# A two-layer diffusion trunk on eight cores: a longer lag in one attention, norm sums carried into the next phase, and smaller pieces at its ends

## The chip, the cores and the metric

The kernel runs as one program on the 8 cores of one Trainium2 chip. Each core computes its own share; nothing passes between cores. The time is device microseconds of the slowest core. The profile is that of one execution.

## The reference

Two groups of requests pass through one set of weights: prompts (`x_prompt`, 16 x 256 tokens of width 1024, bidirectional attention inside each sequence) and latents (`x_sample`, 2 x 2048 tokens, which also read 512 cached context keys).

```python
def trunk(x, cond, W, rope_e, rope_o, cache):
    for l in range(2):
        sh1, sc1, g1, sh2, sc2, g2 = modulation(cond, W['w_mod'][l], W['b_mod'][l])
        h = rmsnorm(x, W['g_mix_norm'][l]) * (1 + sc1) + sh1
        # l = 0: 8 heads with 2 kv heads beside 8 latent heads (low-rank q and kv), keys: all + context
        # l = 1: 16 heads, 2 kv heads, a learned sink; latents read a window of +-128 tokens + context
        o, own = (even_mixer if l == 0 else odd_mixer)(h, ...)
        x = x + g1 * o
        h = rmsnorm(x, W['g_ffn_norm'][l]) * (1 + sc2) + sh2
        x = x + g2 * conv_ffn(h, ...)   # silu(conv3(gate)) * val, width 2816, then down to 1024
    return rmsnorm(x, W['g_final']), states
```

`rmsnorm` divides by the root of the mean square over the 1024 channels.

## The kernel before, in words

Activations lie channels first: 8 blocks of 128 channels on the partitions, tokens along the free axis. A core owns 512 prompt tokens (two sequences) and 512 latent tokens with a halo of 130 on either side, in all 772, taken as chunks of 386 and 386 (in layer 1, as 514 in chunks of 257 and 257). Each engine executes its own list in the order of the program; semaphores tie the lists. There is no planner: `ring(n)` (line 306) hands out PSUM banks by one counter modulo n, `hold` (line 310) notes who must have freed a bank, and `room` makes TensorE wait for that.

**Norms** (lines 418 to 499). ScalarE squares each of the 8 blocks (`square_part`), TensorE adds the squares over the partitions with a matmul of ones into the norm's bank (`sum_part`), ScalarE makes Ln and Exp of it (`norm_rstd`). `norm_apply` multiplies block by block on VectorE (`tm`, three buffers) and adds gain and shift on ScalarE.

**Phases.** Prompt projections of layer 0; prompt attention; norm sums of two latent chunks and modulations 8 to 11 (`mods`, line 372); the prompt's output projection; latent keys, values and queries chunk by chunk (`latent_kv`, `latent_q`); expanded keys and values; latent attention of layer 0, 16 units of 20 tiles of 128 keys; output projection; FFN up and down over prompt and latents together; projections of layer 1; prompt attention; latent attention with a band mask, into which the prompt's output projection, norm and FFN up are filled tile by tile (`fill_pe`, `fill_act`, `fill_dve`); the prompt's FFN down in two parts around the latents' output projection; the latents' FFN; final norms.

**Attention** (`pair_attention`, line 778). A unit is two heads; for each key tile TensorE makes the scores of both into a pair of banks, ScalarE the exponentials (`pt`), and `lag` tiles later TensorE multiplies them with the values into the unit's accumulators. With `slots=3` the accumulators are banks 6 and 7 alone, and VectorE copies both out at a unit's end (`copy_out`, line 910). A column block of ones beside the values makes the softmax sums. With `recip_act` ScalarE forms the reciprocal as exp(-ln) (`fin`) and VectorE multiplies one unit later (`scale_out`); otherwise VectorE's `recip` does it.

**Residual phases** (`add_out`, line 1029). For each output block TensorE multiplies, VectorE adds to x (line 1049), ScalarE squares for the next norm, and TensorE takes up the square `lag` outputs later. The last `lag` sums come at the phase's end, before the next phase begins. It serves `project_out` (lag 2, 8 matmuls an output) and `ffn_down` (lag 1, 22 matmuls an output), in `ring(5)`.

## Time and profile before

| | |
|---|---|
| median of 3 runs | 1361.17 us (1360.04 to 1362.06) |
| the profiled execution | 1361.93 us |
| span of its slowest core (core 4) | 1360.9 us |
| spans of the other cores | 1353.5 to 1360.7 us |
| TensorE matmul busy | 1169.6 us, 86% |
| VectorE busy | 728.4 us, 54% |
| ScalarE busy | 772.8 us, 57% |
| GpSimd busy | 118.1 us, 9% |
| mean granted TensorE clock, core 4 | 0.937 of 2.4 GHz |
| layer-0 latent attention | from about 307 to 560 us |
| FFN of layer 0 | from about 590 to 883 us |
| layer-1 latent attention, with filled-in work | from about 979 to 1156 us |

How to read it: times count from the first instruction of core 4. PE is TensorE, PEld its weight loads, DVE VectorE, ACT ScalarE, POOL GpSimd, SP SyncE. A line number is that of the program, and can be that of a helper: L450 is every norm sum, L443 every square of a norm, L459 and L461 its Ln and Exp, L484 and L490 the two halves of a norm's application, L1049 every residual addition.

### The profile page before, as it was taken

To read this page: it belongs to the slowest core of one execution; us is meant where nothing else is said; L and a number is where in the kernel's file an instruction comes from. 1 tells how busy PE (TensorE), PEld (TensorE's weight loads), DVE (VectorE), ACT (ScalarE), POOL (GpSimd) and SP (SyncE) were. 2 spreads that over 40 slices of the span, in tenths; PEclk is the share of its full clock that TensorE was granted. 3 is DMA by queue.
4 is the path that set the end of the run, shared out by engine and by line. 5 is a ranking of instruction groups with operands and counts; after the bars stand their busy time and mean duration, and the time that the engine had idled before them with its cause. 6 is when DMAs were issued, how large, how long until landed. Compare 5 with 4: busy or idle time off the path is not lost.

```text
span 1360.9 us, 24932 instructions; the slowest of 8 cores (1353.5 to 1360.9 us)
## 1 busy us (share of the span) xinstructions
PE 1169.6 (86%) x7479; PEld 655.6 (48%) x7479; DVE 728.4 (54%) x1284; ACT 772.8 (57%) x1302; POOL 118.1 (9%) x187
## 2 busy tenths in 40 slices
PE   2677777689989999899999999988578999898995
PEld 1333344235545555445555555546344554547852
DVE  0368455572463333476666621267766888436732
ACT  2466557659989999564344311264676676434421
POOL 1040000030000000000000000100001122101100
PEclk8777888789999999999999999989798999999998
DMA  9991302245533743344333063550112555808901
GB/s 181 194 187 56 79 16 83 73 96 94 93 64 63 129 80 58 49 89 79 61 63 63 17 121 61 87 109 1 23 22 47 94 94 94 144 1 179 150 15 63
DMA packets 31852, 111.25 MB, mean 82 GB/s; under 512 B 5104, under 2 KB 8592, under 8 KB 30448
## 3 DMA queue, kind: packets, MB, share of 16 engines
q0 software_dynamic: 22752, 86.29, 37.9%
q1 hardware_dynamic: 8976, 23.35, 5.5%
q8 instruction: 72, 1.18, 0.4%
q14 instruction: 52, 0.43, 0.1%
HBM read 188.44 MB, written 5.83 MB: 143 GB/s over the span
## 4 chain that ended last, share of the span: by engine, by line
PE 71%; DVE 13%; issue 7%; ACT 5%; DMA 3%; DVEq 0%; POOL 0%; ACTq 0%; POOLq 0%
PE ps L1660 18%; PE ps L1736 12%; PE ps L825 9%; PE ps L841 9%; PE ps L2035 5%; PE ps L1167 4%; PE ps L1078 3%; DMA wkv<-w_kv 3%; PE ps L621 2%; PE ps L1837 1%; PE ps L450 1%; ACT pt L877 1%; DVE ot L915 1%; ACT sqr L443 1%; DVE ot L956 1%
## 5 line engine op out<-in xcount | busy, mean ns | idle before, releaser
L877 ACT ACTIVATE pt<-ps 128x772 bf16<-128x772 f32 (+7 forms) x496 | 335.4, 763 | 60.1 <-PE ps L841 57.9
L1660 PE MATMUL ps<-h2s,wup 128*128 128x387 bf16 (+3 forms) x1408 | 199.0, 301 | 5.5 <-DMA wup<-w_up_r 2.6
L1660 PEld LDWEIGHTS ps<-h2s,wup 128*128 128x128 bf16 x1408 | 136.8, 97 | 66.7 <-issue 7.7
L1673 ACT ACTIVATE ct<-ps,consts 128x386 f32<-128x386 f32 (+2 forms) x110 | 71.2, 648 | 138.0 <-PE ps L1660 99.8
L1698 DVE SCALAR_TENSOR_TENSOR ct<-ps,consts,ct 128x256 f32<-128x256 f32 (+3 forms) x110 | 64.9, 590 | 72.2 <-ACT ct L1673 72.1
L1736 PE MATMUL ps<-actT,wdn 128*128 128x386 bf16 (+1 forms) x528 | 99.3, 343 | 0.0
L915 DVE COPY ot<-ps 128x394 f32<-128x394 f32 x32 | 16.7, 563 | 146.6 <-PE ps L825 146.6
L443 ACT ACTIVATE sqr<-xTs 128x386 bf16<-128x386 f32 (+2 forms) x56 | 28.3, 510 | 113.9 <-DVE xTs L1049 113.9
L2035 PE MATMUL ps<-h2p,wup 128*128 128x512 bf16 x352 | 89.5, 382 | 3.9 <-DVE ct L2057 3.5
L1049 DVE SCALAR_TENSOR_TENSOR xTs<-ps,mod,xTs 128x386 f32<-128x386 f32 (+2 forms) x56 | 33.4, 599 | 107.7 <-PE ps L1736 83.4
L825 PE MATMUL ps<-pt,Va 128*128 128x386 bf16 (+1 forms) x320 | 79.9, 332 | 10.2 <-DVE ot L915 9.1
L825 PE MATMUL ps<-pt,Vb 128*128 128x386 bf16 (+1 forms) x320 | 78.3, 326 | 9.1 <-DVE ot L915 8.7
L1660 PE MATMUL ps<-h2p,wup 128*128 128x512 bf16 x352 | 79.1, 379 | 0.0
L841 PE MATMUL ps<-QbT,KbT 96*128 96x386 bf16 x320 | 78.1, 325 | 0.3 <-issue 0.2
L450 PE MATMUL ps<-sqr,onesb 128*128 128x512 bf16 (+3 forms) x120 | 42.8, 366 | 35.1 <-ACT sqr L443 33.6
L1736 PEld LDWEIGHTS ps<-actT,wdn 128*128 128x128 bf16 x528 | 51.2, 97 | 44.4
L1701 DVE SCALAR_TENSOR_TENSOR ct<-ps,consts,ct 128x256 f32<-128x256 f32 (+3 forms) x110 | 65.0, 591 | 11.5
L443 ACT ACTIVATE sqr<-xTp 128x512 bf16<-128x512 f32 x40 | 24.3, 625 | 80.4 <-DVE xTp L1049 73.4
L1582 POOL DMA_DIRECT2D wup<-w_up_r x66 | 35.7, 542 | 381.3 <-PE ps L1660 267.1
L1678 ACT ACTIVATE ct<-ct 128x386 f32<-128x386 f32 (+2 forms) x110 | 54.1, 492 | 7.2 <-DVE ct L1701 7.0
L1660 PEld LDWEIGHTS ps<-h2p,wup 128*128 128x128 bf16 x352 | 34.3, 98 | 39.7 <-issue 0.2
L841 PE MATMUL ps<-QaT,KaT 128*128 128x386 bf16 x160 | 52.5, 328 | 0.7 <-ACT Vb L1453 0.4
(265 smaller groups left out, 2007.6 us busy)
## 6 DMA issues: line engine op xcount, KB each, us to landing
wup<-w_up_r POOLq DMA_DIRECT2D x66, 512.0 KB, 5.3
wa<-w_mod POOLq DMA_DIRECT2D x36, 512.0 KB, 6.6
wdn<-w_down_r POOLq DMA_DIRECT2D x8, 704.0 KB, 7.4
wdx<-w_down_r POOLq DMA_DIRECT2D x8, 704.0 KB, 14.2
wm<-w_mod POOLq DMA_DIRECT2D x8, 512.0 KB, 15.3
woute<-w_out_e POOLq DMA_DIRECT2D x2, 2048.0 KB, 23.8
xTs<-xc SPq DMA_DIRECT2D x2, 1544.0 KB, 26.1
wino<-w_in_o POOLq DMA_DIRECT2D x1, 2560.0 KB, 19.1
```

What stands on the lines that cost most here:

```text
L443: A.activation(sqr[g % 4][:, 0:N.n], N.x(c), AF.Square).then_inc(n_sq.sem, n_sq.one())
L450: T.matmul(banks[N.h.b][:, 0:N.n], onesb[:], sqr[g % 4][:, 0:N.n], start=(c == 0), stop=(c == 7)).then_inc(n_mm.sem, n_mm.one())
L825: ins = T.matmul(banks[un["acc"][half].b][:, c0:c1], v_, pt[(un["t0"] + tt) % npt][:nk, half, c0:c1], start=first, stop=last_)
L841: ins = T.matmul(banks[h.b + half][:nk, c0:c1], k_, q_, start=True, stop=True)
L877: A.activation(pt[t % npt][:nk, :, a:b], ps[:nk, h.b:h.b + 2, a:b], AF.Exp, scale=un["scale"]).then_inc(h.empty, 1)
L1167: ins = T.matmul(banks[h.b][0:rows, 0:n], w[:, kc, c0:c0 + rows], hsrc[:, kc, hoff:hoff + n], start=(kc == 0), stop=(kc == 7))
L1660: ins = T.matmul(banks[h.b][:, 0:c1 - c0], wup[q % 4][:, kc, w0:w0 + 128], U["h"][:, kc, c0:c1], start=(kc == 0), stop=(kc == 7))
L1673: A.activation(ct[i % 4][:, 0:v1 - v0], banks[hg.b][:, s_:s_ + v1 - v0], AF.Identity, bias=cb[:, jj:jj + 1], scale=cw[:, jj, 1:2]).then_in ...
L1698: V.scalar_tensor_tensor(c_[:, :, lo:n], lg, cw[:, jj, 0:1], c_[:, :, lo:n], ALU.mult, ALU.add).then_inc(own_dve.sem, own_dve.one())
L1701: V.scalar_tensor_tensor(c_[:, :, 0:hi], rg, cw[:, jj, 2:3], c_[:, :, 0:hi], ALU.mult, ALU.add).then_inc(ff_c2.sem, ff_c2.one())
L1736: ins = T.matmul(banks[h.b][:, 0:ch["n"]], w[:, jj, :], ch["act"][:, jj, ch["off"]:ch["off"] + ch["n"]], start=(jj == 0), stop=(jj == NJ - 1))
L2035: ins = T.matmul(banks[h.b], wup[q % 4][:, kc, 128 * what:128 * what + 128], h2p[:, kc, :], start=(kc == 0), stop=(kc == 7))
```

## The change

- Layer-0 latent attention: values five tiles behind scores (before: three), seven probability buffers (before: five).
- The last unit's reciprocal of both prompt attentions: on VectorE (`recip`), no longer Ln and Exp on ScalarE.
- `add_out` with `keep=True` leaves its last sums in `carry`; the next phase issues them (`flush_sums`) behind its first output. `clear_ring` skips a bank that a carried norm still uses.
- `add_out` begins with an activation of one column, Ln, on ScalarE.
- Banks: the sums of the first two latent chunks in 4 and 5, the modulations 8 to 11 in banks 0 to 3, the prompt's first FFN norm in 7 (before 5).
- FFN down of layer 0: blocks 6 and 7 chunk after chunk, three weight buffers, and the prompt's next norm applied inside it, after output 20 (`early`). The order of the outputs is then 0 to 5 for all three chunks, prompt 6 and 7, chunk one 6 and 7, chunk two 6 and 7.
- Layer-1 latent attention: own buffers, allocated beside those of the prompt attention; the prompt's norm is applied one block a tile, not two.
- The latents' output leaves in pieces of 2, 2, 2, 1 and 1 blocks from two queues (before: 4 and 4 from one).

```diff
         def mods(lo, hi):
-            hs = [hold(ring(), by=mod_add, at=k + 1, told=False) for k in range(lo, hi)]
+            hs = [hold(ring(4) if lo else ring(), by=mod_add, at=k + 1, told=False) for k in range(lo, hi)]
...
+        def norm_apply_dve(N):
+            V.wait_ge(n_rs.sem, N.ready)
+            for c in range(8):
+                norm_part_dve(N, c)
+
+        def norm_apply_act(N, l, k, j, dst):
+            for c in range(8):
+                norm_part_act(N, c, l, k, j, dst)
+            N.mul_done = n_mul.n
+
+        carry = []
...
                 for u, t in pend:
-                    if recip_act:
+                    if recip_act and u < len(units) - 1:
                         fin(u)
...
                 if recip_act:
-                    scale_out(len(units) - 1)
+                    recip(len(units) - 1)
...
-            N = Norm(lambda c, a=a, b=b: xTs[:, c, a:b], b - a, bank=ring())
+            N = Norm(lambda c, a=a, b=b: xTs[:, c, a:b], b - a, bank=4 + ci)
...
+        def clear_ring():
+            b = ring()
+            while carried(b):
+                b = ring()
+            return b
+
+        def carried(b):
+            return any(N.h.b == b for m, N in carry)
+
+        def flush_sums():
+            for m, N in carry:
+                sum_part(N, m)
+            carry.clear()
+
-        def add_out(work, mm, l, k, lag=2, after=None):
+        def add_out(work, mm, l, k, lag=2, early=None, keep=False):
...
                     mm(i, m, ch, h)
+                    if i == 0:
+                        flush_sums()
                     if i >= lag and due[i - lag][1] is not None:
                         sum_part(due[i - lag][1], due[i - lag][0])
-                for m, N in due[len(work) - lag:]:
-                    if N is not None:
-                        sum_part(N, m)
+                carry.extend(d for d in due[len(work) - lag:] if d[1] is not None)
+                if not keep:
+                    flush_sums()
...
-                    if after is not None and i == after[0]:
-                        after[1]()
+                    if early is not None and i == early[0]:
+                        norm_apply_dve(early[1])
...
                 done = None
-                for m, ch, h in work:
+                A.activation(warm[:, plan["warm"]:plan["warm"] + 1], epsb[:, 0:1], AF.Ln)
+                plan["warm"] += 1
+                for i, (m, ch, h) in enumerate(work):
...
+                    if early is not None and i == early[0]:
+                        norm_apply_act(*early[1:])
...
             def kv_tensor():
                 lin(hk, wkv, 0, 128)
+                flush_sums()
...
-        NF = Norm(lambda c: xTp[:, c, :], TP, bank=5, own=rsp)
+        NF = Norm(lambda c: xTp[:, c, :], TP, bank=7, own=rsp)
         out_p = project_out(woute, ld_woe, [dict(ready=(hp_fin.sem, 8), OT=lambda kc: OTp[:, kc, :], x=lambda m: xTp[:, m, :],
-                                           n=TP, cond=0, norm=NF)], 0)
+                                           n=TP, cond=0, norm=NF)], 0, keep=True)
...
-        pair_attention(units, False, lag=3, npt=5, beside=beside, pad=8, late=late, slots=3)
+        pair_attention(units, False, lag=5, npt=7, beside=beside, pad=8, late=late, slots=3)
...
-        wdn = [mem.alloc("wdn%d" % i, [NJ, 128], BF16) for i in range(2)]
+        wdn = [mem.alloc("wdn%d" % i, [NJ, 128], BF16) for i in range(3)]
...
-        out_s = project_out(woute, ld_woe, cs, 0)
+        out_s = project_out(woute, ld_woe, cs, 0, keep=True)
...
                         ins.then_inc(h.full, 1)
+                        if h is hg:
+                            flush_sums()
...
-                dwork = [(m, ch, hold(ring(5))) for m in range(8) for ch in chunks]
+                order = [(m, ch) for m in range(6) for ch in chunks] + [(m, ch) for ch in chunks for m in (6, 7)]
+                dwork = [(m, ch, hold(ring(5))) for m, ch in order]
...
-        ff0 = ffn_down(0, acted, chunks)
-        mem.free("actT")
         A.wait_ge(gm_done.sem, 4)
         A.wait_ge(mod_add.sem, 48)
+        h1p = mem.alloc("h1p", [8, TP], BF16)
+        A.wait_ge(up0.full, up0.at)
+        NP1.out0 = n_out.n
+        ff0 = ffn_down(0, acted, chunks, early=(20, NP1, 1, 0, 0, h1p), keep=True)
+        mem.free("actT", "wdn0", "wdn1", "wdn2")
...
-        norm_apply(NP1, 1, 0, 0, h1p)
...
             for h, c0 in [(pk, 1024)] + [(pq[m], 128 * m) for m in range(2)]:
                 p1_lin(h, c0)
+                flush_sums()
...
-        pair_attention(units, True)
+        old = pair_attention(units, True, keep=True)
...
+        bufs = buffers(257, 6, tag="s")
+        mem.free(*old)
...
-            if OP0 + 29 <= t < OP0 + 33:
-                norm_part_act(NP2, 2 * (t - OP0 - 29), 1, 1, 0, h2p)
-                norm_part_act(NP2, 2 * (t - OP0 - 29) + 1, 1, 1, 0, h2p)
+            if OP0 + 28 <= t < OP0 + 36:
+                norm_part_act(NP2, t - OP0 - 28, 1, 1, 0, h2p)
...
-            if OP0 + 28 <= t < OP0 + 32:
-                if t == OP0 + 28:
+            if OP0 + 27 <= t < OP0 + 35:
+                if t == OP0 + 27:
                     V.wait_ge(n_rs.sem, NP2.ready)
-                norm_part_dve(NP2, 2 * (t - OP0 - 28))
-                norm_part_dve(NP2, 2 * (t - OP0 - 28) + 1)
+                norm_part_dve(NP2, t - OP0 - 27)
...
-        ffn_down(1, None, p_chunk, resident=resident, ms=range(2))
+        ffn_down(1, None, p_chunk, resident=resident, ms=range(2), keep=True)
...
-        out1 = project_out(wouto, ld_wouto, c2, 1)
+        out1 = project_out(wouto, ld_wouto, c2, 1, keep=True)
...
-        ffn_down(1, None, p_chunk, resident=resident, ms=range(2, 8))
+        ffn_down(1, None, p_chunk, resident=resident, ms=range(2, 8), keep=True)
...
-        def final(N, out):
+        def final(N, out, parts=(4, 4)):
...
-        final(NS3, (o_ys, xTs, OWNOFF))
+        final(NS3, (o_ys, xTs, OWNOFF), (2, 2, 2, 1, 1))
```

## Rows read from the trace of the kernel before

**Rows 1.** The page: shares of the chain that ended last.

```profile
PE 71%; DVE 13%; issue 7%; ACT 5%; DMA 3%; DVEq 0%; POOL 0%; ACTq 0%; POOLq 0%
```

**Rows 2.** Timeline (start, duration, what, idle before) at a unit's end, layer-0 attention.

```profile
501.25 14.59 ACT L877 ACTIVATE pt<-ps 128x772 bf16<-128x772 f32 x20 [0.79 <-PE ps L841]
...
515.55 0.50 PE L825 MATMUL ps<-pt,Vb 128*128 128x394 bf16 x2 [1.10 <-DVE ot L915]
...
516.63 0.81 ACT L877 ACTIVATE pt<-ps 128x772 bf16<-128x772 f32 x1 [0.79 <-PE ps L841]
```

**Rows 3.** Timeline at the end of layer 0's prompt attention.

```profile
122.11 0.69 DVE L900 TENSOR_TENSOR OTp<-ot,tm 128x512 bf16<-128x512 f32 x1 [0.17 <-DVE tm L962]
...
123.49 0.69 DVE L900 TENSOR_TENSOR OTp<-ot,tm 128x512 bf16<-128x512 f32 x1 [0.68 <-ACT tm L866]
...
124.73 0.49 DVE L382 TENSOR_TENSOR mod<-ps,consts 128x4 f32<-128x4 f32 x4 [0.55 <-DVE OTp L900]
...
125.31 7.85 PE L1078 MATMUL ps<-OTp,woute 128*128 128x512 bf16 x24 [2.68 <-ACT rs L459]
```

**Rows 4.** The two lines that hold VectorE's reciprocals (min/median/max ns).

```profile
L923 DVE RECIPROCAL rt<-rt x16: 2566/2566/2567, 325.8 to 562.3; 128x386 f32<-128x386 f32 x16
...
L907 DVE RECIPROCAL rt<-rt x16: 1753/1755/1766, 989.7 to 1157.1; 128x257 f32<-128x257 f32 x16
```

**Rows 5.** Timeline at the prompt's last norm sum before latent_kv(0).

```profile
144.65 0.38 PE L450 MATMUL ps<-sqr,onesb 128*128 128x512 bf16 x1 [1.35 <-ACT sqr L443]
```

**Rows 6.** Timeline from layer 0's output projection into its FFN.

```profile
589.94 0.32 PE L450 MATMUL ps<-sqr,onesb 128*128 128x386 bf16 x1 [1.15 <-ACT sqr L443]
...
606.96 15.25 PE L1660 MATMUL ps<-h2s,wup 128*128 128x386 bf16 x92 [1.14 <-DVE actT L1709]
```

**Rows 7.** Timeline from layer 0's FFN down into layer 1's projections.

```profile
879.20 3.76 PE L1736 MATMUL ps<-actT,wdn 128*128 128x386 bf16 x22
...
886.45 5.74 ACT L490 ACTIVATE h1p<-tm,mod,gm 128x512 bf16<-128x512 f32 x8
...
887.39 0.38 PE L1837 MATMUL ps<-h1p,wino 128*128 128x512 bf16 x1 [2.56 <-ACT h1p L490]
...
909.45 2.79 PE L1899 MATMUL ps<-h1s,wino 128*128 128x385 bf16 x16
```

**Rows 8.** One microsecond of TensorE alone (us, busy, clock, DMA), one timeline row.

```profile
894.00:895.00 1.00, 1.00 (x4) 0.50 0.96 149
...
1239.18 5.01 PE L1660 MATMUL ps<-h2s,wup 128*128 128x258 bf16 x29 [2.57 <-DMA wup<-w_up_r]
```

**Rows 9.** Timeline at the start of layer 1's latent attention.

```profile
979.22 0.59 PE L841 MATMUL ps<-QcS,KcX 128*128 128x257 bf16 x2 [7.69 <-ACT pt L877]
...
981.84 0.28 DVE L937 TENSOR_TENSOR pt<-pt,band 110x220 bf16<-110x220 bf16 x1 [2.56 <-ACT pt L877]
```

**Rows 10.** Timeline beside the filled-in norm of layer 1.

```profile
1021.12 0.59 PE L825 MATMUL ps<-pt,VcX 128*128 128x257 bf16 x2 [5.03 <-ACT rt L858]
```

**Rows 11.** Timeline around the latents' output projection of layer 1.

```profile
1167.54 0.38 PE L450 MATMUL ps<-sqr,onesb 128*128 128x512 bf16 x1 [1.57 <-ACT sqr L443]
...
1177.87 1.28 ACT L459 ACT_TABLE_LOAD   x1
...
1180.61 0.27 PE L450 MATMUL ps<-sqr,onesb 128*128 128x257 bf16 x1 [0.99 <-ACT sqr L443]
...
1186.07 0.27 PE L450 MATMUL ps<-sqr,onesb 128*128 128x257 bf16 x1 [0.72 <-ACT sqr L443]
...
1197.63 0.38 PE L450 MATMUL ps<-sqr,onesb 128*128 128x512 bf16 x1 [1.67 <-ACT sqr L443]
```

**Rows 12.** Timeline at the end, and one microsecond of it (last: GB/s).

```profile
1350.60 5.39 DVE L2199 SCALAR_TENSOR_TENSOR xTs<-xTs,consts,rs 128x512 f32<-128x512 f32 x8 [4.24 <-ACT rs L461]
1353.43 3.05 SPq L2203 DMA_DIRECT2D y_s<-xTs  x2
...
1357.00:1358.00 1.00, 0.00 (x0) 0.00 (x0) 0.00 (x0) 0.00 (x0) 0.00 (x0) 0.50 0.99 385
```

62 lines of the change are left out of this document (36 added, 26 removed).

## Prediction, made before the changed kernel was run

> **What bounds the kernel now.** I read the chain that ended last first: TensorE holds 71% of it, VectorE 13%, ScalarE 5%, and 7% is issue [rows 1]. So a step counts where it lets TensorE start earlier or makes it wait; ScalarE and VectorE count where TensorE waits for them. Then I read the timeline of all engines around each place that the diff touches, for two things: what ends TensorE's wait, and what stands in front of that releaser in its own queue. The long phases of the FFN show no waits. The layer-0 latent attention is a near tie: ScalarE runs 20 exponentials in 14.59 us without a gap, then sits idle 0.79 us at the change of unit, since TensorE had waited 1.10 us for VectorE's copies out of the accumulators [rows 2].
>
> **Lag 5 instead of 3, 7 probability buffers instead of 5 (line 1566).** TensorE's order is score(t), value(t - lag). Score(t) needs the exponential of t - 3 (three slots), and so does value(t - 3): the old lag waits for nothing extra. At a unit's end the last value and the first of the next still stand one score apart, with copy, copy and restart between them, and three scores are still all that ScalarE has in hand. Moving both by two tiles moves the wait, not its length. In numbers: the last value tile of a unit comes one exponential (14.59/20 = 0.73 us) before the first of the next, whatever the lag. I take 0; bounds: -0.65 (two value tiles out of the way once) and, against the argument, all 15 idle stretches of 0.79 us, 11.9 us (a rival).
>
> **Last prompt unit's reciprocal on VectorE, layer 0.** Before, VectorE ends unit 6's product at 122.11 + 0.69 = 122.80, idles 0.68 us, and multiplies unit 7 at 123.49 [rows 3]. Now it computes the reciprocal in between. 257 columns take 1755 ns and 386 take 2566 [rows 4], 6.29 ns a column, so 512 take 3.36 us: unit 7's product starts at 126.3, +2.8. TensorE's out-projection (125.31) waited for the bank of the second chunk's norm sums. With those in banks 4 and 5 and the modulations in banks 0 to 3, counting the ring's turns gives its first output bank 1, freed by the last of the four modulation additions, behind that product in VectorE's queue. It starts at 128.1: **+2.8**, bounds +2.3 and +3.0. The norm roots that ScalarE now does earlier free nothing that is waited for.
>
> **Carried sums in latent_kv(0).** TensorE idled 1.35 us for the last square [rows 5]. Now it runs hk's 8 matmuls there, then the sums; but h0 falls by the ring's count into bank 7, NF's, and waits for NF's Ln. **-0.5**, bounds 0 and -1.7.
>
> **Layer 0's output projection into the FFN.** The wait of 1.15 us before the last sum goes, but the sum now stands behind 8 matmuls of 512 columns (1.73 us, 0.34 us later than the square allowed). What TensorE really waits for is at 606.96: the first SiLU products, behind ScalarE's root and its 16 norm applications [rows 6]. That chain starts 0.34 us later: **+0.35**, bounds -1.1 and +0.5. The third down-weight buffer only brings loads forward; no load was late here.
>
> **End of layer 0's FFN.** Before, the last 386-column output starts at 879.20 and lasts 3.76; the prompt's projections start at 887.39 and, waiting for h1p, run slowly; the latent ones start at 909.45 [rows 7]. After, the prompt's norm is finished in the shadow of four outputs of 3.76 us. Its eight applications take 5.74 us of ScalarE, from 875.4 to 881.1, and VectorE's residual addition 21 stands behind its eight products. So the sum of output 21, due at 879.0, comes at 881.7: a new wait of 2.7 us. TensorE is then through at 885.5, the first projection covers the last sum, and the second waits 0.8 us for bank 7's Ln. With 8 projections of 1.73 us and the 1.8 us one, the latent ones start at 903.9: -5.5. Against that stands the clock: after 2.57 us without work the next 29 matmuls took 5.01 us, not 3.1, at 1.2 GHz [rows 8]. I charge 1.8: **-3.7**, bounds -2.2 and -5.5. The ring, copies and rope chain behind it just move.
>
> **Last prompt unit, layer 1.** Before, ScalarE held back the latent exponentials for unit 7's Ln and Exp and TensorE idled 7.69 us [rows 9]. They now start some 3.8 us earlier. But the first band mask (981.84) is VectorE's, and VectorE is at the reciprocal (3.36) and product (0.69) until 982.1; behind the mask wait value tile 4 and the first piece of the filled-in projection. The gain ends there, and TensorE returns from a second wait of 3.5 us: **+0.7**, bounds -1 and +3.
>
> **Norm applications one a tile.** Two a tile held ScalarE while TensorE sat 5.03 us until unit 3's accumulators were copied [rows 10]. By the new order three applications, not four, stand ahead of that copy: 1.0 us sooner; but the eighth now comes with tile 42, where the first up matmuls want it. **-0.8**, bounds +0.5 and -2.
>
> **Layer 1's small ends.** The wait of 1.57 us before the output projection is filled with its first output, 8 matmuls of 0.107: **-0.9**. The table load at 1177.87 is drawn to an idle time and with it goes a wait of 0.99: **-1.0** [rows 11].
>
> Then the part that I think costs. The last sums of c2[1] move behind the first down output, 22 matmuls, 4.75 us, where they had waited 0.72. The second chunk's root stands in ScalarE's queue ahead of all 16 applications, and the prompt's next square behind these. Sum 15 moves from 1186.07 to 1189.6, and that shift of 3.5 goes through roots, applications, the edge masks and the square to the sum at 1197.63 [rows 11], now 1201.1. TensorE, done with two outputs at 1194.4, waits 6.7 us instead of 1.67. Four outputs are left either way: +3.5. And the clock falls: between 1.6 us (as in [rows 8]) and 3.3 (half speed for the 6.5 us from 888.6 on, of which one row shows the last second), 2.2 taken. **+5.7**, bounds -1 (were the chain not passed on) and +6.8.
>
> The last FFN's start gains nothing: TensorE comes to its first projections 0.9 us sooner, but the ninth needs a bank that VectorE frees only after final(NP3), eight products of 0.67 us behind the same root as before.
>
> **The end.** The last load before Ln goes from the path, **-1.3**. The output left in two DMAs, issued at 1353.43 and 2.7 us later, and moved at 385 GB/s [rows 12]: 2 MB in 5.45 us, as fast as VectorE makes it (256 KB in 0.67 us). The first issue comes after two products, 1.3 us sooner: **-1.4**, bounds -0.5 and -2.
>
> ScalarE: Activation LUTs, section What ACT_TABLE_LOAD costs, in the Trainium skill, adds a drain of about 1380 ns to the 1283 ns of a load. The trace shows the 1.28 us, and TensorE's whole wait behind that load and the root is 0.99, so no drain beside it. With the drain the sum would be 2.8 us lower.
>
> **Sum:** 2.8 - 0.5 + 0 + 0.35 - 3.7 + 0.7 - 0.8 - 0.9 - 1.0 + 5.7 - 1.3 - 1.4 = -0.05 us. The profiled execution took 1361.9, so 1361.9 after; that one lay 0.8 above the median, so I forecast **1361.1**. 0.2% (2.7 us) is about what a measurement tells from no change.
>
> **Rivals.**
> - Main, 0.55: gains and losses cancel; own range 1357.5 to 1364.5.
> - The carried sums cost nothing before the down projection, 0.15: the applications would have to reach TensorE by 1196 all the same. Against: one queue, in order. -1 for +5.7: 1354.4.
> - The lag does remove the idle stretches, 0.08. For: 15 waits of just this kind; against: three slots. 1349.2.
> - Slower, 0.18: TensorE's clock stays at half after the three new waits (881.7, 982.5, 1201) as long as from 888.6 to 895. Each then costs 3.25, 9.75 in all, where I hold 1.8 + 0.5 + 2.2 = 4.5: 1366.3. It decides from 2.4 us each. For: 0.50 at 894 [rows 8]; against: 1.9 lost at 1239.
> - Each of the two loads taken off the path costs a second stretch as long as itself, 1.28 us, 0.04. Against: the wait of 0.99 behind a load in [rows 11]. 1358.5. The rule of the Trainium skill named above would make it 1358.3.
>
> Faster: the second, third and last (0.27) and 0.12 of the main case, 0.39. Slower: 0.16 of the clock and 0.06 of the main, 0.22. Same 0.39. The range 1353.5 to 1365.5 leaves out the lag's case, half of the clock's and a little of the second.
>
> **What would show it.** ScalarE still idle 0.8 us at every change of unit; the out-projection near 128.1; a wait near 881.7 and the latent projections some 5.5 us sooner (less the clock); the first band mask right behind VectorE's reciprocal; one wait of 6 to 7 us in the prompt's down projection; no load at the last Ln. I am wrong if TensorE goes through that down projection with under 3 us of wait, or if the attention gets shorter by more than 1 us.

## The result, and the profile after

The change made the kernel slower. Its time is 1364.6 us (median of 9 runs, most within 1363.7 to 1365.4), the kernel before took 1361.1 beside it (1358.7 to 1362.1): ratio 1.0029, 95% interval 1.0018 to 1.0039, or 3.5 us more. The forecast was 1361.1, no change. 1364.6 lies inside its range, but what it held likeliest did not happen, and the sign was one to which it gave 0.22.

In some runs of this study the cores of one die, and in the first run of `q_two` all cores, were disturbed and lost some per cent; the stretches and single times below leave them out, the ratios and intervals do so only in part, and where a total says nothing the text goes by stretches. The spans of the single cores of one execution differ by up to 10 us. They differ in the first phases (start to first exponential, 85.4 to 88.7 us before; out-projection to first latent exponential, 179.4 to 184.3 after) and by the clock, as is shown further down. So the two are compared in stretches, from one instruction to another on the same core, and of each stretch the median over the eight cores is given. "SiLU" names in this table, and in the texts on the runs, the activation by which ScalarE takes a gate out of its bank just ahead of its SiLU.

| from ... to (the event's start) | before | after | difference | forecast |
|---|---|---|---|---|
| start ... first exponential | 86.6 | 87.6 | +1.0 | 0 |
| ... first modulation addition (out-projection) | 36.08 | 38.39 | +2.3 | +2.8 |
| ... first latent exponential, layer 0 | 181.4 | 183.0 | +1.6 | -0.5 |
| ... last one of that attention | 250.8 | 249.85 | -0.95 | 0 |
| ... eighth SiLU, layer 0 | 56.9 | 57.9 | +1.0 | +0.35 |
| ... first square of the down projection | 174.05 | 175.53 | +1.5 | 0 |
| (19th square, 74.73 later in both) ... fourth copy of Q, layer 1 | 44.08 | 40.52 | -3.6 | -3.7 |
| ... last prompt exponential | 59.5 | 59.5 | 0 | 0 |
| ... 13th latent exponential | 22.6 | 24.3 | +1.7 | +0.7 |
| ... 44th | 37.9 | 37.6 | -0.3 | -0.8 |
| ... last one | 126.4 | 126.2 | -0.3 | 0 |
| ... 13th square of layer 1's latent output projection | 28.15 | 25.99 | -2.2 | -1.9 |
| ... twelfth SiLU of the last FFN | 62.1 | 67.9 | +5.8 | +5.7 |
| ... last square | 99.25 | 99.9 | +0.6 | 0 |
| ... last Ln | 2.58 | 1.30 | -1.3 | -1.3 |
| ... end | 11.88 | 10.46 | -1.4 | -1.4 |

(A sum of medians need not be the median of the sum: from the first exponential to the end the median core takes 4.4 us more.) The differences add to 5.5 us. Nine of the rows came out within half a microsecond. The miss is in the rows that hold nothing in the forecast or too little: the start +1.0 (its median lies between 86.5 and 88.6 in the kernels of this study, and no edit touches it), the way to the first latent exponential 2.1 more than forecast, the first down output +1.5, the 13th latent exponential 1.0 more; the lag took 0.95 back.

In the page of the changed kernel the chain's shares have barely moved [rows 1].

```profile
PE 71%; DVE 14%; issue 7%; ACT 4%; DMA 2%; DVEq 0%; POOL 0%; ACTq 0%; POOLq 0%
```

The timelines that follow are core 4's, the core of the rows of before (start, duration, engine, line, operation, idle before it and what ended it). First a unit's end in the layer-0 attention:

```profile
503.46 14.58 ACT L897 ACTIVATE pt<-ps 128x772 bf16<-128x772 f32 x20 [0.79 <-PE ps L861]
...
502.39 0.50 PE L845 MATMUL ps<-pt,Vb 128*128 128x394 bf16 x2 [1.09 <-DVE ot L935]
```

ScalarE still idles 0.79 us and TensorE 1.09, where it had been 0.79 and 1.10 [rows 2]: five tiles of lag did not shorten the wait, as argued. Then the end of layer 0's prompt attention:

```profile
121.75 3.35 DVE L927 RECIPROCAL tm<-tm 128x512 f32<-128x512 f32 x1
125.20 0.69 DVE L920 TENSOR_TENSOR OTp<-ot,tm 128x512 bf16<-128x512 f32 x1
126.07 0.48 DVE L383 TENSOR_TENSOR mod<-ps,consts 128x4 f32<-128x4 f32 x4 [0.18 <-DVE OTp L920]
127.30 1.91 PE L1120 MATMUL ps<-OTp,woute 128*128 128x512 bf16 x4 [4.44 <-DVE mod L383]
```

The reciprocal takes 3.35 us, by the 6.29 ns a column worked out from [rows 4] 3.36, and the out-projection is let go by a modulation addition, at 127.30 instead of 125.31 [rows 3]. Next the first matmul after layer 0's last projections, TensorE alone at two places:

```profile
308.63 0.32 PE L861 MATMUL ps<-QaT,KaT 128*128 128x386 bf16 x1 [1.05 <-DVE Vb L1496]
...
786.84 3.40 PE L1782 MATMUL ps<-actT,wdn 128*128 128x512 bf16 x15 [1.54 <-DVE actT L1754]
```

The first latent score waits 1.05 us for a copy by VectorE, where it had waited 0.39 for one by ScalarE, in the kernel before:

```profile
306.82 0.32 PE L841 MATMUL ps<-QaT,KaT 128*128 128x386 bf16 x1 [0.39 <-ACT Vb L1453]
```

And the FFN's down projection waits 1.54 us for a gated product, where before TensorE's one wait from 600 to 790 us was the 1.14 of [rows 6]. The forecast has neither. The end of that down projection:

```profile
878.64 5.75 ACT L491 ACTIVATE h1p<-tm,mod,gm 128x512 bf16<-128x512 f32 x8 [0.96 <-DVE tm L485]
...
878.79 3.76 PE L1782 MATMUL ps<-actT,wdn 128*128 128x386 bf16 x22
884.95 0.32 PE L451 MATMUL ps<-sqr,onesb 128*128 128x386 bf16 x1 [2.40 <-ACT sqr L444]
885.19 5.44 PE L1782 MATMUL ps<-actT,wdn 128*128 128x386 bf16 x22
...
893.66 3.61 PE L1885 MATMUL ps<-h1p,wino 128*128 128x512 bf16 x16 [0.98 <-ACT rs L460]
```

All that was forecast is there [rows 7]: the applications (5.75) ahead of the square, a new wait of 2.40 (2.7 said), one of 0.98 for bank 7 (0.8), and the slow stretch: 22 matmuls take 5.44 us, where the same before the wait took 3.76. Those 1.68 were charged at 1.8. The start of layer 1's latent attention:

```profile
975.08 0.59 PE L861 MATMUL ps<-QcS,KcX 128*128 128x257 bf16 x2 [4.39 <-ACT pts L897]
...
977.63 3.35 DVE L927 RECIPROCAL rt<-rt 128x512 f32<-128x512 f32 x1
...
981.69 0.90 DVE L957 TENSOR_TENSOR pts<-pts,band 110x220 bf16<-110x220 bf16 x3
982.10 0.34 PE L845 MATMUL ps<-pts,VcS 110*128 110x110 bf16 x2 [3.54 <-DVE pts L957]
```

The latent scores wait 4.39 us, not 7.69 [rows 9], and the first latent exponential comes 6.99 us behind the last prompt one, not 10.93; the first band mask stands behind VectorE's reciprocal and product and comes at 981.69; and the second wait is 3.54 us (3.5 said). The clock behind it is in the sums of 7 and 6 us, first the changed kernel, then the one before (time, busy of five engines with their counts, the granted share of TensorE's clock, DMA share, GB/s):

```profile
975.00:982.00 7.00, 3.48 (x18) 2.24 (x18) 6.66 (x8) 3.02 (x6) 0.00 (x0) 0.74 0.00 0
982.00:988.00 6.00, 5.68 (x23) 3.19 (x25) 1.93 (x5) 0.97 (x3) 1.07 (x2) 0.50 0.53 83
```

```profile
976.00:983.00 7.00, 3.78 (x20) 2.72 (x20) 2.72 (x6) 4.33 (x8) 1.07 (x2) 0.50 0.08 13
983.00:989.00 6.00, 5.76 (x37) 3.02 (x35) 3.02 (x7) 3.90 (x9) 0.00 (x0) 0.94 1.01 191
```

Before, the engine was back at 0.94 of its clock from 983 on and issued 37 matmuls in those six microseconds; after, it ran at half of it (1.2 GHz) until 988 and issued 23. The forecast had charged 0.5 us for it. This is so in five of the eight cores; the other three were back at full clock sooner and reached the 13th latent exponential in 23.1 us instead of 24.3. Then the filled-in norm, and the carried sums of layer 1's output projection:

```profile
1022.30 0.59 PE L845 MATMUL ps<-pts,VcX 128*128 128x257 bf16 x2 [2.44 <-ACT rts L878]
```

```profile
1168.47 0.38 PE L451 MATMUL ps<-sqr,onesb 128*128 128x512 bf16 x1 [0.69 <-ACT sqr L444]
...
1183.69 4.70 PE L1782 MATMUL ps<-actP,wdx 128*128 128x512 bf16 x21
1188.23 0.38 PE L451 MATMUL ps<-sqr,onesb 128*128 128x257 bf16 x2
1188.45 4.91 PE L1782 MATMUL ps<-actP,wdx 128*128 128x512 bf16 x22
1199.51 0.59 PE L451 MATMUL ps<-sqr,onesb 128*128 128x512 bf16 x1 [6.15 <-ACT sqr L444]
...
1188.76 0.48 ACT L460 ACTIVATE rs<-ps,epsb 128x257 f32<-128x257 f32 x1 [4.07 <-PE ps L451]
1189.65 7.97 ACT L491 ACTIVATE h2s<-tm,mod,gm 128x257 bf16<-128x257 f32 x16
```

The wait of 5.03 [rows 10] is 2.44. The two sums stand behind a down output; ScalarE, idle 4.07 us, takes the root at 1188.76 and then 16 applications in a row; and TensorE, two outputs further, stands for 6.15 us (6.7 said), where it had stood for 1.67 [rows 11]. Last, the end:

```profile
1351.22 0.69 ACT L460 ACTIVATE rs<-ps,epsb 128x512 f32<-128x512 f32 x1 [0.67 <-PE ps L451]
1352.73 5.39 DVE L2247 SCALAR_TENSOR_TENSOR xTs<-xTs,consts,rs 128x512 f32<-128x512 f32 x8 [2.96 <-ACT rs L462]
1354.23 4.30 SPq L2253 DMA_DIRECT2D y_s<-xTs  x3
1355.55 2.34 ACTq L2253 DMA_DIRECT2D y_s<-xTs  x2
```

No load stands ahead of Ln, VectorE waits 2.96 us where it had waited 4.24 [rows 12], the 1.28 of the load less, and the first store leaves 1.5 us after the first product instead of 2.8. (The page ScalarE: Activation LUTs, section What ACT_TABLE_LOAD costs, in the Trainium skill, adds a drain of about 1380 ns to a load; with the load gone only its 1283 ns went, so the trace does not agree.)

### The profile page after: what moved, and what is told of

Same layout as the page of the kernel before. It is cut to its first block, busy times and chain, and to the rows that moved or that the text cites. A ratio compares the mean times of both kernels' runs of the same rounds, so it can differ in the third digit from the quotient of the medians.

```text
span 1362.9 us, 24874 instructions; the slowest of 8 cores (1352.9 to 1362.9 us)
## 1 busy us (share of the span) xinstructions
PE 1165.4 (86%) x7414; PEld 656.7 (48%) x7479; DVE 734.4 (54%) x1288; ACT 771.9 (57%) x1305; POOL 118.4 (9%) x187
## 4 chain that ended last, share of the span: by engine, by line
PE 71%; DVE 14%; issue 7%; ACT 4%; DMA 2%; DVEq 0%; POOL 0%; ACTq 0%; POOLq 0%
PE ps L1703 18%; PE ps L1782 12%; PE ps L845 9%; PE ps L861 9%; PE ps L2084 5%; PE ps L1120 3%; PE ps L1209 3%; DMA w<-w_mod 2%; PE ps L451 2%; PE ps L634 2%; DVE ot L935 1%; PE ps L1885 1%; PE ps L1180 1%; PE ps L1484 1%; DVE ot L976 1%
## 5 line engine op out<-in xcount | busy, mean ns | idle before, releaser
L897 ACT ACTIVATE pt<-ps 128x772 bf16<-128x772 f32 (+1 forms) x352 | 264.3, 865 | 25.1 <-PE ps L861 23.6
L897 ACT ACTIVATE pts<-ps 128x514 bf16<-128x514 f32 (+1 forms) x144 | 71.5, 516 | 41.2 <-PE ps L861 40.2
L2084 PE MATMUL ps<-h2p,wup 128*128 128x512 bf16 x337 | 87.0, 383 | 5.6 <-DVE ct L2106 3.0
L1703 PE MATMUL ps<-h2p,wup 128*128 128x512 bf16 x334 | 77.8, 379 | 0.9
L1746 DVE SCALAR_TENSOR_TENSOR ct<-ps,consts,ct 128x256 f32<-128x256 f32 (+3 forms) x110 | 65.1, 591 | 11.5
L444 ACT ACTIVATE sqr<-xTp 128x512 bf16<-128x512 f32 x40 | 24.3, 625 | 80.4 <-DVE xTp L1087 73.0
L1087 DVE SCALAR_TENSOR_TENSOR xTp<-ps,mod,xTp 128x512 f32<-128x512 f32 x24 | 17.9, 750 | 67.4 <-PE ps L1782 60.1
## 6 DMA issues: line engine op xcount, KB each, us to landing
woute<-w_out_e POOLq DMA_DIRECT2D x2, 2048.0 KB, 24.3
```

The lines of the kernel that those rows point to most:

```text
L444: A.activation(sqr[g % 4][:, 0:N.n], N.x(c), AF.Square).then_inc(n_sq.sem, n_sq.one())
L897: A.activation(pt[t % npt][:nk, :, a:b], ps[:nk, h.b:h.b + 2, a:b], AF.Exp, scale=un["scale"]).then_inc(h.empty, 1)
L1703: ins = T.matmul(banks[h.b][:, 0:c1 - c0], wup[q % 4][:, kc, w0:w0 + 128], U["h"][:, kc, c0:c1], start=(kc == 0), stop=(kc == 7))
L1746: V.scalar_tensor_tensor(c_[:, :, 0:hi], rg, cw[:, jj, 2:3], c_[:, :, 0:hi], ALU.mult, ALU.add).then_inc(ff_c2.sem, ff_c2.one())
L2084: ins = T.matmul(banks[h.b], wup[q % 4][:, kc, 128 * what:128 * what + 128], h2p[:, kc, :], start=(kc == 0), stop=(kc == 7))
```

## The experiments

All are one or more edits of the changed kernel, timed beside the kernel before. Where a ratio is given, it is to that kernel, with its 95% interval.

### The bank counter on its old turns

The accumulator banks are handed out by one counter for the whole program. The change takes two turns out of it (the two chunk norms have banks of their own), and a turn more or less later, where it steps over the bank of a carried sum. Counting the counter's turns in both programs: the last two units of layer 0's up projection use banks 1 to 4 after the change, and the first down output is given bank 3, one of the very last unit's; before it was bank 0, of the fourth last. The edit puts the turns of layer 0 back (six more keep layer 1's projections where the changed kernel has them, since a projection in the bank of a carried norm would wait for itself). It does not restore the last down projection: that begins in bank 4 before and in bank 3 after, both of the second last unit, and in bank 2 with this edit, of the third last.

```
+        for _ in range(2): ring()       # ahead of NF = Norm(...)
+        for _ in range(6): ring()       # ahead of pk, pv = ...
+        for _ in range(2): ring()       # ahead of the last ffn_up(1, ...)
```

> The changed kernel with the shared bank counter put back on the turns it had before the change: two turns skipped ahead of layer 0's prompt output projection, six ahead of layer 1's projections (which leaves these on the changed kernel's banks), two ahead of the last FFN. Theory A (part of what the forecast missed is which bank an output falls into): TensorE's wait ahead of the first latent score falls from 1.05 to 0.4 us, the wait of 1.54 ahead of layer 0's first down output goes, the first of 2.06 in the last FFN falls to 0.9; 3.3 us in all, 1361.3 us. Rival (these waits are for the last products of the phase before, whichever bank is taken, and come back at the next instruction that needs them): no gain, 1364.6.

The eighth SiLU to the first square of layer 0's down projection: 174.05 us, that of before to the hundredth, 1.48 less than after; TensorE goes into the down projection without a wait. The first score waits 0.39 us again for ScalarE's copy, but the stretch that ends there is no shorter (182.9 us instead of 183.0, and single cores spread over 5 us). So two of the three waits were the bank, and the second of them alone shows in a stretch. The third was not: the wait of 2.06 in the last FFN stayed. Another came in its place: 44.63 us instead of 46.40 from the 42nd SiLU of the last FFN to the last square, 1.77 less than in both kernels, since the last down projection no longer begins in a bank of the second last unit. This gain repairs nothing that the change had done. TensorE there, the kernel before, then the kernel with this edit and the next one:

```profile
1306.06 9.66 PE L1736 MATMUL ps<-actS,wdx 128*128 128x512 bf16 x44 [1.70 <-DVE actS L1709]
```

```profile
1294.78 1.81 PE L1705 MATMUL ps<-h2s,wup 128*128 128x258 bf16 x15
1296.74 9.44 PE L1784 MATMUL ps<-actS,wdx 128*128 128x512 bf16 x43 [0.15 <-issue]
```

The ratio is 0.9994, 0.9892 to 1.0096, which says nothing of 1 to 3 us.

### The carried sums ahead of the last down outputs

```
-        out1 = project_out(wouto, ld_wouto, c2, 1, keep=True)
+        out1 = project_out(wouto, ld_wouto, c2, 1)
```

> The changed kernel with the last two sums of layer 1's output projection multiplied at its own end again, not behind the first output of the prompt's down projection. Theory A (the forecast's term of +5.7): the wait of 6.15 us inside that down projection falls to 1.7, the chain of roots and applications starts 3.5 us sooner; with what the clock gives back 3.7 to 4.9 us, 1359.7 to 1360.9 us. Rival (the cost is mostly hidden, since the same down outputs stand at the end of the chain either way): under 1 us, 1363.6 or more.

From the 13th square of layer 1's latent output projection to the second SiLU of the last FFN: 38.78 us instead of 44.06, 5.3 less (3.50 of it up to the root, 1.77 in the slow stretch after the long wait). TensorE then waits 0.73 us for the sum and 1.27 behind it:

```profile
1184.20 0.27 PE L451 MATMUL ps<-sqr,onesb 128*128 128x257 bf16 x1 [0.73 <-ACT sqr L444]
1184.65 9.44 PE L1782 MATMUL ps<-actP,wdx 128*128 128x512 bf16 x43 [0.18 <-issue]
1195.37 0.38 PE L451 MATMUL ps<-sqr,onesb 128*128 128x512 bf16 x1 [1.27 <-ACT sqr L444]
```

The rival is out. Before took 40.33 for the same, 1.5 more: its waits for the prompt's sums on either side were 1.67 and 1.57 us, here they are 1.27 and 0.68, the second by the carry into the last up projection. Time 1358.2 and 1358.6 us; ratio 0.9963, 0.9857 to 1.0068.

### The last reciprocals on ScalarE again

Both with a new argument of pair_attention, given in layer 0 for the one and in layer 1 for the other:

```
-                    if recip_act and u < len(units) - 1:
+                    if recip_act and (last_act or u < len(units) - 1):
                         fin(u)
...
-                if recip_act:
+                if recip_act and last_act:
+                    scale_out(len(units) - 1)
+                elif recip_act:
                     recip(len(units) - 1)
```

> The changed kernel with the reciprocal of layer 0's last prompt unit on ScalarE again (Ln and Exp); layer 1's stays on VectorE. Theory A: the output projection starts 2.3 us sooner, and nothing takes it back: 1362.3 us. Rival (what follows waits for loads or for work of other engines that does not move): 1364.6.

Layer 0: 36.07 instead of 38.39 to the modulation addition, and 182.1 instead of 183.0 in the next stretch: 3.2 us in all, none of it taken back. The second part is within the spread of single cores, but in every kernel of this study it takes 182.1 us or less with this reciprocal on ScalarE and 182.9 or more with it on VectorE; why is not shown. Time 1357.6 us, one execution; ratio 0.9958, 0.9838 to 1.0078.

> The changed kernel with the reciprocal of layer 1's last prompt unit on ScalarE again; layer 0's stays on VectorE. Theory A: the first latent exponential comes 3.9 us later, but the wait of 3.54 behind the first band mask and the slow stretch after it go; 1.7 us gained from the last prompt exponential to the 13th latent one: 1362.9 us. Rival (the slow stretch belongs to any wait here, the one of 7.7 us too): no change, 1364.6, or 1 us slower.

Layer 1: 23.2 instead of 24.3 us from the last prompt exponential to the 13th latent one, 1.1 gained where 1.7 was expected. TensorE waits once, 8.33 us. Three cores of the changed kernel take 23.1 us with no edit, though, so the gain hangs on the clock. Compared at the same granted clock over this stretch, VectorE's reciprocal is 0.7 us slower at 0.85 (23.06 against 22.41 us, the second in the kernel with all four edits) and 1.1 at 0.79 and 0.78 (24.31 against 23.19). The ratio is 1.0061, 1.0023 to 1.0099; the next pair asks the same in another kernel.

### All four together, and with layer 1's reciprocal left on VectorE

> All four edits of the runs before together: bank counter on its old turns, the two sums at the end of layer 1's output projection, both last reciprocals on ScalarE. If the pieces add (1.5 for the first down output and 1.3 for the last FFN's down projection, 5.3 for the sums, 2.3 and 1.1 for the reciprocals, and up to 1.7 where the projections of layer 1 ran faster): 11.5 to 13 us under the changed kernel, some 1352 us, and 9 under the kernel before. Rival (freed time is lost again to a slower clock or to loads that are then late): half of it, 1358.

> The same, but layer 1's last prompt reciprocal stays on VectorE. Theory A (the early start of the latent exponentials is given back by a wait of 3.5 us and a slow stretch): 1.1 to 1.6 us slower than with both on ScalarE, 1353.5. Rival (the early start is worth its 3.9 us once the clock holds): 1 to 2 us faster, 1350.5.

All four: 1349.9 us beside 1361.4, ratio 0.9914, 0.9900 to 0.9928. The pieces add: 12.9 us less than in the changed kernel from the first exponential to the end, where 11.5 to 13 was expected. With layer 1's reciprocal on VectorE 1351.6, ratio 0.9928, 0.9914 to 0.9942: the intervals overlap, the stretch says 23.17 against 22.41 us. That is 0.8, but in the best kernel below the same stretch takes 23.3 us with the reciprocal on ScalarE; the clock moves it by as much.

### The old lag in layer 0's latent attention

```
-        pair_attention(units, False, lag=5, npt=7, ...
+        pair_attention(units, False, lag=3, npt=5, ...
```

> The changed kernel with the old lag of 3 and 5 probability buffers in layer 0's latent attention. Theory A (the lag moves waits and only takes two value tiles out of the way in the one unit where VectorE is late): from the first to the last exponential of this attention 0.9 to 1.1 us longer, 1.07 of it in the unit beginning with the 120th to 140th exponential, 1365.6. Rival (the lag is worth nothing, and the difference lies in the banks): no difference, 1364.6.

Both theories missed: 1362.0 us beside 1361.4, ratio 0.9995, 0.9975 to 1.0015, some 3 us faster than the changed kernel. In stretches: attention 248.1 (249.85 with lag 5), 1.7 less to the fourth copy of Q in layer 1, 1.2 less to the 13th latent exponential, 1.2 less in the last latent attention, 1.2 more at the first latent exponential. Each of the four gains is as large as one slow stretch, and three of them lie where the edit changes nothing. In the best kernel (below) the same edit goes the other way: there the attention took 250.65 us with lag 3 and 249.47 with lag 5.

Nearly all of both comes from one unit, the seventh, where VectorE reaches its copies late. These are its 20 tiles (columns as above): before (lag 3), after (lag 5), two cores of this run (lag 3), and one core of the next run, whose edit lies behind this phase (lag 5):

```profile
399.36:419.68 20.32, 17.00 (x114) 9.07 (x113) 9.19 (x17) 14.80 (x22) 1.06 (x2) 0.83 0.29 53
```

```profile
401.21:420.48 19.27, 15.80 (x114) 8.68 (x112) 10.36 (x19) 14.68 (x22) 1.06 (x2) 0.91 0.34 58
```

```profile
403.87:423.19 19.32, 15.96 (x114) 8.42 (x113) 9.20 (x17) 14.63 (x22) 1.05 (x2) 0.91 0.32 57
401.20:418.93 17.73, 14.37 (x114) 7.87 (x112) 9.19 (x17) 14.45 (x22) 1.05 (x2) 1.00 0.36 61
```

```profile
405.00:425.33 20.33, 16.85 (x114) 9.00 (x112) 10.38 (x19) 14.78 (x21) 1.05 (x2) 0.83 0.35 58
```

At a granted clock of 0.91 lag 3 takes 19.32 us and lag 5 19.27; at 0.83 lag 3 takes 20.32 and lag 5 20.33. So what looked like the worth of the lag is the clock of one unit: 0.83 in all eight cores before, 0.91 in all eight after, 1.00 in five of this run. Whether the lag has a part in where the clock falls is open; with lag 5 it was 0.91 in nearly all cores of all runs, with lag 3 it was 0.83, 0.91 or 1.00.

### The prompt's norm of layer 1 not applied early

```
-        ff0 = ffn_down(0, acted, chunks, early=(20, NP1, 1, 0, 0, h1p), keep=True)
+        ff0 = ffn_down(0, acted, chunks)
...
+        norm_apply(NP1, 1, 0, 0, h1p)
```

> The changed kernel with the prompt's norm of layer 1 applied after the whole down projection, its sums there too, and the order of the last outputs kept (prompt's outputs 6 and 7 ahead of the latents'). Theory A (the forecast's term of -3.7, here measured -3.56 from the last down outputs to the first latent projections): 3.0 to 3.7 us slower there, 1368. Rival (the order alone gives the gain, since the prompt's norm is then known four outputs earlier): under 1 us slower, 1365.

The edit also drops the `keep`, so the last sum stands at the phase's end again. 44.46 us instead of 40.52, and 44.08 before: the whole gain of 3.6 to 3.9 is the early application with the carried sum, which this run does not part, and the new order of outputs gives nothing by itself. Time 1370.7 and 1373.8 us, ratio 1.0079, 1.0060 to 1.0098, more than the stretch explains; the median core takes 4.4 us longer from the first exponential to the end.

### Norm applications two a tile

```
-            if OP0 + 28 <= t < OP0 + 36:
-                norm_part_act(NP2, t - OP0 - 28, 1, 1, 0, h2p)
+            if OP0 + 29 <= t < OP0 + 33:
+                norm_part_act(NP2, 2 * (t - OP0 - 29), 1, 1, 0, h2p)
+                norm_part_act(NP2, 2 * (t - OP0 - 29) + 1, 1, 1, 0, h2p)
```

> The changed kernel with the norm applications of layer 1's prompts two a tile again, one tile later, on both engines. Theory A (the forecast's -0.8 for one a tile; the stretch after against before shows -0.36): 0.4 to 0.9 us slower in the stretch from the 44th to the 60th latent exponential, the wait of 2.44 us before unit 3's accumulators near 5 again; 1365.2. Rival (the waits behind the first up matmuls take it all back): no difference.

The stretch to the 44th latent exponential takes 40.5 us instead of 37.6: 2.9 more, beyond both. TensorE's wait is back at its old length:

```profile
1021.74 0.59 PE L845 MATMUL ps<-pts,VcX 128*128 128x257 bf16 x2 [5.04 <-ACT rts L878]
```

So one a tile is worth 2.9 us in the changed kernel, although after is only 0.3 faster than before there; two a tile in the changed kernel take 2.6 more than in the kernel before, with the same wait. The clock goes with it (columns as above, this run, then the changed kernel, 13.7 us each from where the clock fell):

```profile
1017.50:1031.20 13.70, 8.37 (x34) 4.43 (x34) 7.33 (x13) 9.25 (x17) 0.72 (x1) 0.50 0.01 1
```

```profile
1019.00:1032.70 13.70, 7.84 (x40) 4.20 (x42) 8.86 (x15) 11.39 (x21) 0.98 (x1) 0.75 0.01 1
```

In this run TensorE stayed at half its clock for the whole time, in the changed kernel and before for half of it (0.75 in both). So the wait is that of before, and what differs is a clock that stays low for longer behind it; why it does is open. Ratio 1.0069, 0.9998 to 1.0140.

### Layer 0's carries undone, and the old lag in the best kernel

```
-        out_s = project_out(woute, ld_woe, cs, 0, keep=True)
+        out_s = project_out(woute, ld_woe, cs, 0)
```

> The four edits together, and layer 0's output projection too multiplies its last two sums at its own end again, not behind the first matmuls of the FFN. Theory A (the carry there costs a little: the sum stands behind eight matmuls of 512 columns, and the longer wait of 1.92 us before the second latent chunk is followed by a slow stretch in most cores of the four-edit kernel): from the last attention exponential to the eighth SiLU 56.9 us as before, 1.0 to 3.1 less than with the carry; about 1348.5 us. Rival (the carry is worth the 1.15 us wait that it removes): 1351.5.

> The same as the one before it, with lag 3 and 5 buffers in layer 0's latent attention. Theory A (the lag only moves waits, and the 1.6 us seen in single units are the clock's): between 1 us faster and 1 us slower than lag 5, from the first to the last exponential 268 to 271 us. Rival (lag 5 takes value tiles out of the way): 1 to 2 us slower than lag 5.

From the last attention exponential to the eighth SiLU 57.1 us, where the four-edit kernel took 60.05 and the changed one 57.9. With the carry TensorE waits 1.92 and then about 1 us for VectorE, and in five cores of the four-edit kernel a long stretch at half clock follows; without the carry it is missing. Beside the changed kernel, where such a stretch is short or missing, it is 0.8 less. Time 1347.2 us, beside 1360.9 to 1361.5 in the kernel before, 1.0% less. (Over all executions the ratio is 0.9858, 0.9775 to 0.9941, and with lag 3 0.9934, 0.9896 to 0.9973; the lags are compared by their stretches alone.) The same kernel once more:

> The kernel of k_best once more, for its time beside the three others: 1348 us, 1.0% faster than before. Rival (layer 0's carry is worth its wait): 1351.5.

1347.1 us, the stretches as above. With the sums behind the first latent projections undone as well:

> k_best with the last two sums of layer 0's prompt output projection at its own end, not behind the first eight matmuls of the latent projections. Theory A (the forecast's -0.5, the stretch shows -0.17): 0.2 to 0.5 us slower up to the first latent square. Rival (bank 7 or the order costs what is gained): no difference or 0.3 faster.

181.8 us to the first latent exponential instead of 182.1; 1347.2 us. The cores spread over 4 us here, so no effect of this carry, -0.5 in the forecast, is seen either way.

### The two decisive edits alone

Bank turns and the carried sums of layer 1, and nothing else.

> The changed kernel with two edits alone: the bank counter on its old turns and the two sums of layer 1's output projection at its own end. Theory A (these two are what the forecast missed or what decides): 1.5 for the first down output, 1.7 for the last FFN's down projection, 5.3 for the sums, 0.3 for the first score: 8.8 us under the changed kernel, 1355.8 us, 0.4% faster than before. Rival (the forecast missed by the clock, which falls after any wait): 4 us under it, 1360.6, no different from before.

> The changed kernel with the bank counter on its old turns and the carried sums of layer 1's output projection undone, once more for its total. Theory A: the stretches measured so far add to 8 to 9 us under the changed kernel, 1355.8 us, 0.4% faster than before. Rival (what the stretches give is lost at their borders): no different from before, 1361.

1352.5 us beside 1360.4, ratio 0.9938, 0.9920 to 0.9957; expected were 1355.8. These two edits turn the change from 0.29% slower into 0.62% faster, some 12 us for the slowest core and 9.8 for the median one. Of these, 1.5 lie at the first down output, 5.3 in the carried sums, 1.8 at the last down projection (a bank that neither kernel had used there), and 1.7 in the 22 matmuls after the wait of 2.40 in layer 0's down projection, which no edit touched. TensorE there in this kernel, and its clock (columns as above) in the changed kernel and in this one:

```profile
882.03 0.32 PE L451 MATMUL ps<-sqr,onesb 128*128 128x386 bf16 x1 [2.40 <-ACT sqr L444]
882.40 3.76 PE L1784 MATMUL ps<-actT,wdn 128*128 128x386 bf16 x22
```

```profile
885.20:890.60 5.40, 5.40 (x24) 2.75 (x24) 0.00 (x0) 1.13 (x3) 0.00 (x0) 0.68 0.00 0
```

```profile
882.40:886.10 3.70, 3.70 (x23) 2.22 (x24) 0.00 (x0) 1.11 (x2) 0.00 (x0) 1.00 0.02 4
```

The same wait, to the hundredth, and once it costs 1.7 us of clock and once none.

### The prompt's last norm behind the last up projection

The eight products of final(NP3) and the store of y_p are recorded ahead of the last FFN's VectorE work; this moves them behind it, in the best kernel.

```
-        final(NP3, (o_yp, xTp, 0))
         acted, up1 = ffn_up(1, units, 4, actS, 2 * NJ)
+        final(NP3, (o_yp, xTp, 0))
         ffn_down(1, acted, chunks, resident=resident)
```

> k_best with the prompt's last norm multiplied and stored behind the last FFN's gated products, ahead of its down projection, not ahead of them. Theory A (the eight products hold the bank that the ninth projection needs): the wait of 2.07 us early in the last FFN falls to 0.9 or less, and the loads of up weights, 2 to 3 us late beside the 1 MB store, come in time: 2 to 3.5 us faster than k_best, 1345 us. Rival (the products only move in front of the down projection's additions, five banks deep, and the loads are late by themselves): no faster, or slower by the 5.4 us of the eight products.

> The kernel with the prompt's last norm behind the last FFN's gated products, once more for its total. Theory A: 4 us from the stretch between the second and the twelfth SiLU of the last FFN: 1343 us, 1.3% faster than before. Rival: the slowest core gains less than the median one, 1345.5.

57.9 us instead of 62.5 to the twelfth SiLU, and nothing lost later. TensorE at the start of the last FFN, the changed kernel and this one:

```profile
1231.78 1.30 PE L1703 MATMUL ps<-h2s,wup 128*128 128x258 bf16 x8 [2.06 <-DVE ct L1746]
1233.99 7.98 PE L1703 MATMUL ps<-h2s,wup 128*128 128x256 bf16 x56 [0.91 <-DVE actS L1754]
1242.47 2.81 PE L1703 MATMUL ps<-h2s,wup 128*128 128x258 bf16 x24 [0.50 <-DMA wup<-w_up_r]
```

```profile
1206.69 13.36 PE L1707 MATMUL ps<-h2s,wup 128*128 128x256 bf16 x120
1220.73 14.46 PE L1707 MATMUL ps<-h2s,wup 128*128 128x258 bf16 x130 [0.68 <-DMA wup<-w_up_r]
```

The waits of 2.06 and 0.91 are gone. In the kernel that this edit starts from, a third one went with them, for a load of up weights:

```profile
1230.06 5.12 PE L1707 MATMUL ps<-h2s,wup 128*128 128x258 bf16 x45 [2.40 <-DMA wup<-w_up_r]
```

It is 0.68 now. The edit moves the products and the 1 MB store together, so which of them had made the load late is not shown. Time 1341.8 to 1343.8 us beside 1360.4, some 1.3% less than before; over more executions, four of them near 1359, the ratio is 0.9911, 0.9867 to 0.9956. This is the fastest kernel of the study.

## Why the prediction was wrong

The likeliest case, gains and losses that cancel, was wrong in its sum: the terms that it held came out mostly as said, and places that it held at nothing, or gave the wrong sign, cost 3.5 to 4.4 us. By its own steps:

- **The lag**: the argument holds, ScalarE's idle stretches of 0.79 us stayed. Put at 0, bound -0.65; measured -0.95, and 1.05 of it lie in the seventh unit, whose granted clock was 0.83 before and 0.91 after. At equal clock that unit takes the same with either lag. So the step was right, and a clock that the sum did not hold made the difference.
- **Reciprocal, layer 0**: mechanism right, +2.3 (+2.8 said). The modulation addition stands 0.18 us behind the product, not 0.55 [rows 3], and that is most of the difference.
- **Carried sums in latent_kv(0), -0.5**: failed, the stretch is 1.6 longer. Moving the reciprocal back to ScalarE gives 0.9 of it; undoing the carry gives nothing that can be told from the spread. The other 0.7, and why the carry gave nothing, stay open.
- **Output projection into the FFN, +0.35**: mis-sized, +1.0. TensorE's wait for the first SiLU products became 1.92 instead of 1.14.
- **What was not in the sum at all: the bank counter behind the first phase.** I counted its turns for the out-projection and for single banks near it, and of the phases behind layer 0's FFN I wrote that they "just move"; the first down output was not looked at. Two turns fewer put it into a bank of the last up unit, +1.48. Of the missed steps this is the one whose cause is shown in full: with the turns put back, the stretch is that of before to the hundredth. By itself it would have moved the sum from -0.05 to 1.4, not to "slower".
- **End of layer 0's FFN**: right in size, -3.6 (-3.7 said). Its parts: 2.40 for a wait of 2.7, 1.68 for a slow stretch of 1.8.
- **Last prompt unit, layer 1**: mechanism right, wait of 3.54 (3.5), size wrong: +1.7 for +0.7. In five cores the clock stayed at half until 988; the three others have +0.5. The reciprocal itself costs 0.7 to 1.1 at equal clock.
- **One a tile**: -0.3 for -0.8 between the two kernels; 2.9 within the changed one, where the clock stayed low for longer with two a tile.
- **Small ends**: right, -2.2 for -1.9.
- **Carried sums before the down projection**: +5.3 measured by undoing them (+5.7 said). The stretch from there to the twelfth SiLU also came out at +5.8, but that is luck: the shorter waits for the prompt's sums gain 1.5 there, and the last FFN's start, put at 0, loses 2.
- **The end**: right, -1.3 and -1.4.

The rival for the slower side, a clock that stays at half after the three new waits, is half true. After the third wait of 6.15 us 1.77 us were lost (2.2 charged), after the first 1.68 (1.8), after the second up to 1.4 more in five cores than in three (0.5 charged; they took 12.85 or 11.47 us from the seventh to the 13th latent exponential). Its 9.75 us did not come.

The steps that failed are thus: -0.5 for the way to the first latent exponential (+1.6), nothing for the first down output (+1.5), and +0.7 for layer 1's last prompt unit (+1.7). The large terms held. The first of them is in part unexplained; the second is the assumption that a phase which the diff does not touch keeps its time when a counter that it shares with the touched ones has moved; the third is a clock that stayed low for longer than was charged.

## What to carry to other kernels

Where buffers or banks are handed out by one counter over the whole program, list the turns of every phase before and after a change, not only of the phase that was edited; look whose buffer each phase's first output gets. A sum carried into the next phase must find something shorter than its chain to hide behind: eight matmuls of 0.107 us were cheap, 22 of 0.214 in front of a root and 16 applications cost 5.3 us. And products that only a store needs belong behind the work that feeds TensorE, even if they are ready first: here that gave 4.6 us.

## What the hardware showed that was not expected

A wait does not have a fixed price in clock. The same 2.40 us without work in layer 0's down projection was followed by 22 matmuls in 5.44 us in one kernel (granted 0.68 over the stretch) and in 3.76 in another (1.00); and the cores of one run differ in the same way, 38.84 or 40.5 us from that place to the fourth copy of Q. The unit of the attention whose clock is shown above took 17.7, 19.3 or 20.3 us. Single stretches therefore differ by 1.0 to 1.7 us, this unit by up to 2.6, with no edit in them, and a gain of that size is no result by itself, not even in a stretch that an edit does touch: it has to be compared at equal granted clock, or made again in a second kernel.
